# Spreading VectorE's sum, product and turn of an FFN tile over steps, and other places for folds and gate biases

### What is the reference?

```python
for layer in range(2):
    mod = silu(c) @ w_ada[layer] + b_ada[layer]            # [1, 6 * 2048]
    sh_m, sc_m, g_m, sh_f, sc_f, g_f = split(mod, 6)
    h = rms_norm(x, norm_mix_gain[layer]) * (1 + sc_m) + sh_m
    x = x + g_m * (pool_mixer(h) if layer == 0 else hgrn2_mixer(h))
    h = rms_norm(x, norm_ffn_gain[layer]) * (1 + sc_f) + sh_f
    a, b = split(h @ w_ffn_in[layer], 2)                   # w_ffn_in 2048 x 11264
    x = x + g_f * ((silu(a) * b) @ w_ffn_out[layer])       # w_ffn_out 5632 x 2048
return rms_norm(x, final_gain)
```

### Which lines change?

- `add_value` is cut: the sum stays at step 4 of a gate chunk, the product (`multiply_value`) goes to step 5, `turn_hidden` to step 7. `take_value` for j > 9 stays at step 4, its turn goes to step 7, also in the first chunk of `ffn_out`.
- MOVE goes from 1 to 2: each pair of quad moves comes one step later, so the last two pairs, and not only the last, fall into the next gate chunk (steps 0 and 1).
- The two halves of a gate unit's bias are added behind folds 5 and 11, each with a wait of VectorE for the fold before and for the addition itself. TensorE waits for the unit's last fold as well as for the biases.
- Three units get other spans: (1, SC_F, 0) from H0 + 16..80 to H0 + 14..54 (taken at + 65, before at + 91), (1, G_M, 1) from H0 + 92..156 to H0 + 62..126, (1, G_F, 0) from H0 + 168..256 to H0 + 136..248. SyncE's loads of their tiles move with them.

```diff
--- before.py
+++ after.py
@@ -88,7 +88,7 @@
     AHEAD = 4
     NA = 9
     EVAC = 7
-    MOVE, MOVES, HIGH = 1, 2, 2
+    MOVE, MOVES, HIGH = 2, 2, 2
     LAST_MOVE, LAST_HIGH = 9, 18
     UPD = 16
     SUM = 3
@@ -145,8 +145,8 @@
               ((1, SH_M, 1), A0 + 244, A0 + 296, None), ((1, SC_M, 0), A0 + 300, A0 + 338, None),
               ((1, SC_M, 1), A0 + 342, OUT0 + 26, None), ((1, SH_F, 0), OUT0 + 30, OUT0 + 66, None),
               ((0, G_F, 1), OUT0 + 72, OUT0 + 112, OUT0 + 126),
-              ((1, G_M, 0), OUT0 + 120, OUT0 + 166, H0 + 14), ((1, SC_F, 0), H0 + 16, H0 + 80, None),
-              ((1, G_M, 1), H0 + 92, H0 + 156, W0 + 47), ((1, G_F, 0), H0 + 168, H0 + 256, A1 + 14),
+              ((1, G_M, 0), OUT0 + 120, OUT0 + 166, H0 + 14), ((1, SC_F, 0), H0 + 14, H0 + 54, None),
+              ((1, G_M, 1), H0 + 62, H0 + 126, W0 + 47), ((1, G_F, 0), H0 + 136, H0 + 248, A1 + 14),
               ((1, SH_F, 1), A1 + 2, A1 + 50, None), ((1, SC_F, 1), A1 + 56, A1 + 106, A1 + 116),
               ((1, G_F, 1), OUT1 + 46, OUT1 + 84, OUT1 + 110)]
     UNITS = HEAD + [b[0] for b in BEHIND]
@@ -777,6 +777,7 @@
                     pe.matmul(modp[0:SQUARE, 0, 0:UW // SQUARE], fours[:, :], parts[:, :], start=True, stop=True).then_inc(unit_reduced, 1)
                     return
                 pe.wait_ge(unit_summed, 2 * (gates_before(u) + 1))
+                ada_used(pe, u * KD + KD - 1)
                 a = unit_buffer(u)
                 pe.wait_ge(unit_taken, u)
                 for o in range(2):
@@ -1518,20 +1519,20 @@
                     ins = dve.scalar_tensor_tensor(a, ada_buffer(slot), cond[:, k:k + 1], a, ALU.mult, ALU.add)
                 ins.then_inc(ada_free[slot], 1)
                 t.tick("folds")
+                if is_gate(u) and k % 6 == 5:
+                    ada_used(dve, n)
+                    add_bias(u, k // 6)
                 if k == KD - 1:
-                    ada_used(dve, n)
-                    if is_gate(u):
-                        add_bias(u)
                     t.tick("unit")
                     t.n["folds"] = 0
 
-            def add_bias(u):
+            def add_bias(u, r):
                 a, at = unit_buffer(u), rows_before(u)
                 dve.wait_ge(bias_loaded[at % 2], biases_loaded(u))
-                for r in range(2):
-                    row = 64 * (at % 2) + 32 * r
-                    b = a[row:row + 1, r * CH:(r + 1) * CH]
-                    dve.tensor_tensor(b, b, bias[row:row + 1, :], ALU.add).then_inc(unit_summed, 1)
+                row = 64 * (at % 2) + 32 * r
+                b = a[row:row + 1, r * CH:(r + 1) * CH]
+                dve.tensor_tensor(b, b, bias[row:row + 1, :], ALU.add).then_inc(unit_summed, 1)
+                dve.wait_ge(unit_summed, 2 * gates_before(u) + r + 1)
 
             def turn_columns(u):
 
@@ -1936,6 +1937,9 @@
                         evacuated(dve, C_M0 + 2 * j + 1)
                     pv = part_value[:, j]
                     dve.tensor_tensor(pv, prod[1][:, :, :], pv, ALU.add).then_inc(prod_free[1], 1)
+
+                def multiply_value(j):
+                    pv = part_value[:, j]
                     dve.wait_ge(silu_ready, layer * NA + j + 1)
                     evacuated(dve, base_b + 2 * j + 1)
                     dve.tensor_tensor(tok[:, :, :], tok[:, :, :], pv, ALU.mult).then_inc(hidden_ready, 1)
@@ -1946,11 +1950,13 @@
                             add_quarter(added[t.get("step")])
                         if j >= 2 and k == HIGH:
                             low_hidden(layer, j - 2)
-                        if j and k == LD - 1:
-                            if j <= NA:
-                                add_value(j - 1)
-                            else:
-                                take_value(base_b, j - 1)
+                        if 0 < j <= NA and k == LD - 1:
+                            add_value(j - 1)
+                        if 0 < j <= NA and k == LD:
+                            multiply_value(j - 1)
+                        if j > NA and k == LD - 1:
+                            take_value(base_b, j - 1)
+                        if j and k == LD + 2:
                             turn_hidden(layer, j - 1)
 
                     def in_value(k):
@@ -1977,6 +1983,7 @@
                             low_hidden(layer, NF - 2)
                         if n == 0 and k == LD - 1:
                             take_value(C_B[layer], NF - 1)
+                        if n == 0 and k == LD + 2:
                             turn_hidden(layer, NF - 1)
                         if n == 0 and k == LAST_HIGH:
                             low_hidden(layer, NF - 1)
```

### Where does the old version spend its time?

One profiled execution on the slowest core, in us unless ns is written; L12 is line 12 of the kernel. 1 busy time (PEld: TensorE's weight loads), 2 busy tenths in 40 slices (PEclk: granted clock), 3 DMA queues, 4 the chain that ended last, 5 costly groups with the idle time before them and its releaser, 6 DMA issues.

```text
span 2143.9 us, 25007 instructions
## 1 busy us (share of the span) xinstructions
PE 2086.6 (97%) x9575; PEld 1673.6 (78%) x9575; DVE 1573.3 (73%) x1617; ACT 1142.7 (53%) x1446; POOL 25.6 (1%) x95
## 2 busy tenths in 40 slices
PE   6879999999999999999999999999999999999998
PEld 2437888877788888788888888878888888888886
DVE  1248998889999887789897887677756676557645
ACT  2415544676665443465555565544456877654443
POOL 2000000000000000020000000000000000000000
PEclk7999999999999999999999999999999999999999
DMA  9999987788899898667676664678855666668664
GB/s 398 417 418 377 369 308 266 273 296 281 286 364 352 328 338 299 225 253 246 236 254 210 234 223 149 190 268 312 287 184 183 204 187 200 193 196 299 233 215 146
DMA packets 149594, 573.33 MB, mean 267 GB/s; under 512 B 17169, under 2 KB 17361, under 8 KB 141921
## 3 DMA queue, kind: packets, MB, share of 16 engines
q1 hardware_dynamic: 149474, 571.73, 75.3%
HBM read 569.56 MB, written 2.10 MB: 267 GB/s over the span
## 4 chain that ended last, share of the span: by engine, by line
PE 87%; DVE 5%; DMA 3%; ACT 3%; issue 2%; SPq 0%; DVEq 0%; ACTq 0%
PE prod L694 27%; PE prod L698 27%; PE prod L695 27%; PE modp L735 2%; DVE w_lo L1477 1%; ACT part_value L1264 1%; DMA ada_head<-in_ada_sections 1%; DMA ada_head<-in_ada_mixed 1%; DMA ada<-in_ada_sections 1%; DVE acc L1518 1%; ACT w_hi L1072 1%; PE small L986 1%; PE small L961 0%; PE small L794 0%; PE prod L668 0%
## 5 line engine op out<-in xcount | busy, mean ns | idle before, releaser
L1072 ACT ACTIVATE w_hi<-raw 128x1024 fp32r<-128x1024 f32 x696 | 735.3, 1060 | 791.7 <-PE prod L698 708.0
L1477 DVE TENSOR_TENSOR w_lo<-raw,w_hi 128x1024 fp32r<-128x1024 f32 x696 | 846.9, 1221 | 404.3 <-ACT w_hi L1072 400.7
L694 PE MATMUL prod<-w_hi,h_hi 128*128 128x512 f32 x2072 | 816.6, 394 | 9.0 <-DVE w_lo L1477 7.2
L695 PE MATMUL prod<-w_lo,h_hi 128*128 128x512 f32 x2072 | 807.7, 390 | 0.0
L698 PE MATMUL prod<-w_hi,h_lo 128*128 128x512 f32 x2072 | 807.7, 390 | 0.0
L694 PEld LDWEIGHTS prod<-w_hi,h_hi 128*128 128x128 f32 x2072 | 389.7, 188 | 97.6 <-DVE w_lo L1477 7.8
L698 PEld LDWEIGHTS prod<-w_hi,h_lo 128*128 128x128 f32 x2072 | 389.5, 188 | 82.0 <-DVE h_lo L1630 0.3
L695 PEld LDWEIGHTS prod<-w_lo,h_hi 128*128 128x128 f32 x2072 | 389.7, 188 | 78.7 <-issue 0.5
L1518 DVE SCALAR_TENSOR_TENSOR acc<-ada,cond,acc 128x1024 f32<-128x1024 f32 x255 | 325.8, 1278 | 1.9 <-DMA ada<-in_ada_sections 0.9
L694 PE MATMUL prod<-w_hi,g_hi 128*128 128x512 f32 x680 | 265.6, 391 | 0.0
L698 PE MATMUL prod<-w_hi,g_lo 128*128 128x512 f32 x680 | 264.6, 389 | 0.0
(11 more groups left out here) (217 smaller groups left out, 1030.3 us busy)
## 6 DMA issues: line engine op xcount, KB each, us to landing
raw<-in_w_ffn_in SPq DMA_DIRECT2D x352, 512.0 KB, 4.5
ada<-in_ada_sections SPq DMA_DIRECT2D x256, 512.0 KB, 6.0
raw<-in_w_ffn_out SPq DMA_DIRECT2D x176, 512.0 KB, 4.5
raw<-in_hgrn_w_in SPq DMA_DIRECT2D x128, 512.0 KB, 3.6
ada_head<-in_ada_sections SPq DMA_DIRECT2D x36, 1024.0 KB, 16.4
raw<-in_hgrn_w_out SPq DMA_DIRECT2D x32, 512.0 KB, 3.5
ada<-in_ada_sections SPq DMA_DIRECT2D x12, 1024.0 KB, 18.5
ada<-in_ada_mixed SPq DMA_DIRECT2D x16, 512.0 KB, 8.1
```

The lines of the kernel that those rows point to most:

```text
L694: pe.matmul(o, hi[:, k, ts], wh, start=(begin and s == 0), stop=False)
L695: pe.matmul(o, hi[:, k, ts], wl, start=False, stop=False)
L1072: act.activation(w_hi[:, slot], raw[:, r], ACT.Copy).then_inc(hi_ready, 1)
L1477: dve.tensor_tensor(w_lo[:, slot], raw[:, r], w_hi[:, slot], ALU.subtract).then_inc(lo_ready, 1)
```

### How long did it take before?

| | us |
|---|---|
| median of 3 runs | 2146.22 (2145.55 to 2146.92) |
| the profiled execution | 2145.66, its span 2143.9 |
| TensorE busy | 2086.6 (97%) |
| VectorE busy | 1573.3 (73%) |
| ScalarE busy | 1142.7 (53%) |
| DMA | 267 GB/s over the span |
| granted TensorE clock | 0.989 of full, 1.00 in each window from 200 to 2100 us |

### Faster or slower?

The kernel now needs 0.79% more time.

The changed kernel takes 2162.7 us (median of 4 runs, 2162.19 to 2163.8) against 2145.89 (2145.12 to 2146.92): a ratio of 1.0079, 95% interval 1.0061 to 1.0096. It is slower by 16.8 us. The profiled execution took 2163.8, its span is 2162.1.

A forecast was written before the change was run, and what follows sets the result against it. TensorE bounds the kernel, waiting only where the VectorE-ScalarE loop exceeds its 21.76 us period. 2145.66 + 12.0 (layer 0) + 4.9 (layer 1) - 1.7 + 0.5 (HGRN) = 2161.4 us; range 2151 to 2169.

The forecast's parts named there:

- the loop of the two queues: FFN gate chunks: turn, ScalarE's moves and w_hi, VectorE's w_lo, sum, turn; 21.76 us, lengthened by the turn's move.
- the main case: Whole kernel: longer loop makes both FFN layers lose, HGRN gains a little; 2161.4 us, chance 0.65.
- rival A: FFN gate chunks: breaking VectorE's run removes the waits, loop stays at or under 21.76 us; 2137.5 us, chance 0.12.
- Layer 1: FFN of layer 1: loop 22.90 us, TensorE waits at step 6 from gate chunk 5 on; +4.9 us, bounds 3 and 7.
- Layer 0: FFN of layer 0: folds also lengthen six loops, chunk 9's turn ends at 595.5; +12.2, taken as 12, bounds 8 and 15.
- MOVE: ScalarE's half of the loop: still 16 moves between turn and w_hi of step 2; only 0.12 us more.
- The HGRN spans: HGRN: last head's wait for masks goes, -1.7 us; denser folds in head 0 cost +0.5, bounds 0 and 3.
- The bias halves: Additions behind folds 5 and 11: hidden where VectorE idles, costing nothing; bounds -0.3 and +0.5 us.
- one fold and 2.6 us more, less the 1.7 us in which it idles: HGRN head 0, by VectorE's step 58: the extra work, less idle time, makes VectorE about 2.1 us late.
- the 1.55 of cover: HGRN head 0: kdec ends at 991.43, TensorE uses it at 992.98, so 1.55 us of lateness costs nothing.
- Rival D: HGRN head 0: idle 1.7 us unusable, kdec 3.8 late, next heads add as much; +3 to +5 us, chance 0.08.
- The two rules: Skill statements the prediction disputed: semaphores cost nothing extra (sum then 2163.1 us); occupancy measures Vector fairly (layer 1, 71%, loses nothing).

The follow-up runs named there:

- turn_only: Kernel before with only the product moved to gate step 5 and the turn to step 7: 2161.32 us, ratio 1.0070.
- after_low7: Changed kernel with g_hi moved from gate step 2 to 6 and g_lo behind the turn of step 7: 2145.14 us, ratio 0.9997.
- before_high6: Kernel before with g_hi and g_lo moved from gate step 2 to step 6: 2139.88 us, ratio 0.9972.
- spans_only: Kernel before with only the three changed HGRN spans: 2147.74 us, ratio 1.0009.
- scf_only: Kernel before with only the span of (1, SC_F, 0) changed, to H0 + 14 to 54: 2149.26 us, ratio 1.0017.
- move_only: Kernel before with only MOVE changed from 1 to 2: 2149.09 us, ratio 1.0014.

### Why was the prediction right?

**The mechanism** was right: the turn's move puts one w_lo and the due folds into the loop of the two queues. The forecast of 2161.4 stands 1.3 us from 2162.7, the main case came true, and rival A fell at the point named: the moves between turn and w_hi did not shorten ScalarE's half enough. turn_only shows the edit; after_low7 and before_high6 show the loop, since two instructions taken out of it and put elsewhere bring TensorE back to the lead. That the sum comes as near as 1.3 us is partly luck: the parts below miss by up to 2.7 us and in part cancel.

**Layer 1**: the forecast was 22.90 from sum to sum and +4.9; measured 22.81 and +4.6. The w_lo pitch and the two moves' pitch are as read. That TensorE waits from chunk 5 on holds too. Where I said "at step 6 of chunks 5 to 9", the lateness also shows at step 0 of the chunk after (1756.65 and three others). These are the waits that the view shows; the pieces at step 6 are too short for it.

**Layer 0**: the forecast was a turn of chunk 9 ending at 595.5; it ended at 594.24, and TensorE was 11.2 us late there, not 12.2. The start was right (the turn of chunk 3 ends at 447.62, forecast 447.4); the six loops took 146.6 us instead of 148.1, and half of that is in chunk 6, whose loop took 24.6 instead of 25.4. The 12.5 us of the whole phase owe 1.6 to the fall of the clock, which no step of the forecast had. So some 10.9 came from the loop and the folds, and that 12.5 stands so near to 12 is luck.

**MOVE** was costed at 0.12 us a loop. Alone it costs 2.9 us in layer 0, because the silu's wait for add_gate stands in ScalarE's half and takes back what the earlier w_hi gains. Beside the moved turn this wait is gone (0.03 us or less before the last six silus in the changed kernel), and layer 1 loses 1.0 more than in turn_only (4.6 against 3.6). Layer 0 without the fall of the clock loses 1.2 less than in turn_only (10.9 against 12.1); no run shows whether MOVE or the bias halves bring that. The parts alone (turn 15.2, MOVE 2.9, spans 1.6, bias -1.5) make 18.2 and not 16.8: they don't add, MOVE's loss and the gain at the last head among them.

**The HGRN spans** are the step that failed: +0.5 for head 0 and -1.7 for the last, measured +1.5 together. The gain is right in size. The bias halves, which I had costed at nothing, would have brought 1.1 of it alone, but the spans bring all of it without them (spans_only). The loss in head 0 is 3.3 us or so, six times the term. The wrong step was "one fold and 2.6 us more, less the 1.7 us in which it idles". VectorE's timelines, the kernel before and then scf_only:

```profile
952.60 1.23 DVE L1477 TENSOR_TENSOR w_lo<-raw,w_hi 128x1024 fp32r<-128x1024 f32 x1 [1.20 <-ACT w_hi L1072]
```

```profile
952.59 1.23 DVE L1477 TENSOR_TENSOR w_lo<-raw,w_hi 128x1024 fp32r<-128x1024 f32 x1 [2.36 <-ACT w_hi L1072]
...
995.23 0.74 DVE L2044 TENSOR_TENSOR kdec<-qT,dec 128x256 f32<-128x256 f32 x2
```

VectorE waits for the same w_hi until 952.6 in both, whatever the folds before it. From there to the kdec scf_only has eight folds instead of six, 2.4 us, and the 2.6 of turn, sum and bias; of the 1.7 us of idle time 1.2 stand in front of that w_lo and 0.2 behind the kdec, so that only 0.3 can be used. That makes 4.7, and the kdec starts at 995.23 instead of 990.68, 4.55 later and not 2.1. Less the 1.55 of cover these are 3.0; TensorE is 3.2 late behind it. Rival D had the unused idle time and the price, 3 to 5 us, though with one fold too few, and with more to come from the next heads, which added 0.2; it came true for this part while the main case held for the rest. Against the profiled execution's own 2163.8 the forecast is 2.4 us short: HGRN +2.7, layer 0 +0.5 (the clock +1.6, the rest -1.1), layer 1 -0.3, and -0.4 outside the three stretches. The median of the runs is 1.1 below that execution, which brings the two to within 1.3.

**The two rules.** Sum to product is 1.32 (1694.18 - 1692.86) as before, w_lo to turn 1.14 (1696.46 - 1695.32) where product to turn was 1.26, so the 0.12 us are saved. The Trainium skill (VectorE: DVE Perf Modes, "The DRAIN you can't avoid") has a run of copies with a semaphore after each take as long as one without; carried over to operations that need each other's results, the time from start to start would not have changed. The trace of the changed kernel disagrees a second time, with these 0.12 us. VectorE is busy for 117.7 of 174.1 us in layer 1, 68%, and TensorE loses 4.6 us to it. The Trainium skill (Perfetto Trace Analysis, "Identifying the Most-Contended Engine") calls occupancy a fair measure of how close Vector is to its roofline. Taken as a forecast, that would have layer 1 lose nothing, and the trace contradicts it.

What wasn't tried: whether a thinner first span (say 16 to 70) would free room for the others without head 0's waits, and how often the clock falls after such waits; in the other profiles of these runs it stayed at 1.00 in each 2 us from 200 to 2100 us.

### What carries over to other kernels?

Where two in-order engines hand work to each other, add up one round of the hand-offs, with everything that is queued between them, and compare it with the period of the engine that is to lead; shares of busy time say nothing about it. Before an instruction is moved to break a run, ask whether it has consumers that close such a round: then each instruction put in front of it lengthens the round by nearly its full time (here 0.9 us for a w_lo of 1.14). What has no consumer soon (here g_hi and g_lo, needed only in the next product) belongs behind the hand-off. Here that brought 6.0 us with the run unbroken, and only made up for the loss with the run broken.

### What did the runs show of the hardware that was not expected?

The granted clock fell to 1.2 GHz for 3.4 us in mid-kernel behind a wait of 1.78 us, with TensorE at work 2.2 of the 4 us before; waits of up to 1.8 us in move_only and 1.7 in turn_only didn't bring it down. What brought it down is open: the waits alone don't tell these traces apart, and in turn_only TensorE worked 2.3 of the 4 us from 590 at an unchanged clock. And waits of TensorE of up to some 0.3 us, of which layer 1 has most, don't show in the view of waits: their first 0.16 us lie in the drawn end of the matmul before, and what is left stands in no view while it is under 0.15. 0.8 us in the view of waits stood for 4.6 us from start to start, each piece with 0.11 us more at the restart.
